# Row stages with the weights stationary in halves of 64 columns and 66 rows moving, and conditioning sums made as columns

### What is the reference?

```python
mod = (silu(c) @ ada_w + ada_b).reshape(B, 6, 1024)      # c: (1, 1024), ada_w: (1024, 6144)
sh1, sc1, g1, sh2, sc2, g2 = [mod[:, j] for j in range(6)]
h = rmsnorm(x) * (1 + sc1) + sh1                         # x: (1, 512, 1024)
u = h @ w_in                                             # 1024 x 7328
o_a, o_b, o_c = rwkv7(u_rw), hgrn2(u_hg), mla(u_mla)     # 512 columns each
gates = sigmoid(u_gate).reshape(B, S, 3, 1024)
y = gates[:, :, 0] * (o_a @ proj_a) + gates[:, :, 1] * (o_b @ proj_b) + gates[:, :, 2] * (o_c @ proj_c)
x = x + g1 * (y @ w_out)                                 # w_out: 1024 x 1024
h = rmsnorm(x) * (1 + sc2) + sh2
u = causal_conv3(h @ ffn_w_up) + conv_b                  # ffn_w_up: 1024 x 5632
x = x + g2 * ((silu(gate) * val) @ ffn_w_down)           # ffn_w_down: 2816 x 1024
out = rmsnorm(x) * final_norm_w
```

### What was edited?

Row stages: the weights become stationary in halves of 64 columns (two side by side in the array), and the 66 rows (64 own and 2 ahead) move. The results have features on the partitions, so the turns of y, of the normed rows and of the w_up tiles go; instead x is turned once ahead of the end of the attention, the sum of squares over features is a product with ones, and the residual and the gate of the last stage are laid out as rows by 16 small products. The tiles q, o, cq and the rwkv tiles that only own rows need are made for 66 (67) rows instead of 128 (130), in the same halves. Conditioning sums: for each slice of 128 features, each block of 128 columns of ada_w is stationary in four tiles of 32 columns, and one column of c moves; this gives the sums as columns and does away with the second product. Two tiles of w_up are computed together, and the copies of the w_up tiles by ScalarE go.

```diff
-OWN_COLS, HALO_COLS = 256, 128
-COLS = OWN_COLS + HALO_COLS
-KEPT = OWN + STRIP
+OWN_COLS = 256
+COLS = 4 * ROWS
+UNSEEN = W - ROWS
...
+            def halves_of_blocks(o, w, moving, first, last, m=64):
+
+                n, blocks = moving.shape[-1], len(w)
+                for c in range(blocks):
+                    for e in range(P // m):
+                        q = pe.matmul(o[m * e:m * e + m, n * c:n * c + n], w[c][:, m * e:m * e + m], moving,
+                                      start=first and c == 0, stop=last and c == blocks - 1)
                 return q
+
+            def block_columns(w, c0, n):
+
+                return [w[:, c0 + P * c:c0 + P * (c + 1)] for c in range(n)]
...
+                elif kind == "ada":
+                    for k in range(k0, k1):
+                        if k == 0:
+                            pe.wait_ge(sem(landed[g][0]), landed[g][1])
+                        q = halves_of_blocks(o, block_columns(by_k(g)[:, k, :], 0, 2), cond[:, k:k + 1], k == 0, k == depth - 1, STRIP)
                 elif kind in ("rw_window", "q", "o", "cq"):
-                    t0 = 0 if kind == "rw_window" else HALO
                     if k0 == 0:
                         pe.wait_ge(sem(landed[g][0]), landed[g][1])
                         pe.wait_ge(sem("h_window"), 1)
                     for k in range(k0, k1):
-                        q = pe.matmul(o[:, 0:HALO + W - t0], by_k(g)[:, k, m0:m1], hwin[:, k, t0:], start=k == 0, stop=k == depth - 1)
-                elif kind == "ada":
-                    q = row_sums(g, o)
-                elif kind == "mod":
-                    pe.wait_ge(*freed(tile_at["ada", g]))
-                    row = sums[:, ada_no[g] % 2, :]
-                    if 12 <= ada_no[g] < 20:
-                        for m in range(2):
-                            q = pe.matmul(o[:, m:m + 1], row[:, P * m:P * (m + 1)], ones[:, 0:1], start=True, stop=True)
-                    else:
-                        half = ada_no[g] % 2
-                        pe.matmul(o[OWN * half:OWN * (half + 1), 0:OWN_COLS], ones[:, 0:OWN], row, start=True, stop=True)
-                        for m in range(2):
-                            x = 2 * half + m
-                            q = pe.matmul(o[STRIP * x:STRIP * (x + 1), OWN_COLS:COLS], ones[:, 0:STRIP],
-                                          row[:, P * m:P * (m + 1)], start=True, stop=True)
+                        q = halves_of_blocks(o, [by_k(g)[:, k, m0:m1]], hwin[:, k, 0 if kind == "rw_window" else 1:], k == 0,
+                                             k == depth - 1)
...
-                    paired = kind == "up" and kn == 2
-
-                    def columns(w, c0, c1):
-
-                        if not paired:
-                            return w[:, c0:c1]
-                        c = m0 + c0 if c0 < OWN_COLS else 512 + m0 + c0 - OWN_COLS
-                        return w[:, c:c + c1 - c0]
-
-                    def operands(k):
-
-                        w = by_k(g + k // kn)[:, k % kn, :]
-                        if kind == "proj":
-                            v = outs[:, 4 * (arg // 2) + k, :]
-                            return v[:, W - OWN:W], v[:, R0 - W0:R0 - W0 + STRIP], w
-                        if kind == "gate":
-                            v = hwin[:, k, :]
-                            return v[:, HALO + W - OWN:HALO + W], v[:, HALO + R0 - W0:HALO + R0 - W0 + STRIP], w
-                        v = (YT if kind == "out" else H2T)[:, k, :]
-                        return v[:, 0:OWN], v[:, OWN:KEPT], w
-
                     for k in range(k0, k1):
                         if k % kn == 0:
                             pe.wait_ge(sem(landed[g + k // kn][0]), landed[g + k // kn][1])
-                        own, _, w = operands(k)
-                        for h in range(2):
-                            pe.matmul(o[OWN * h:OWN * (h + 1), 0:OWN_COLS], own, columns(w, OWN_COLS * h, OWN_COLS * (h + 1)),
-                                      start=k == 0, stop=False)
-                    for k in range(k0, k1):
-                        _, halo, w = operands(k)
-                        for x in range(4):
-                            q = pe.matmul(o[STRIP * x:STRIP * (x + 1), OWN_COLS:COLS], halo, columns(w, P * x, P * (x + 1)),
-                                          start=False, stop=k == depth - 1)
-                        if paired:
-                            if arg % 2 and k in (1, 3, 5):
-                                q.then_inc(sem("first_half"), 1)
-                        elif k == 3 and depth == KD:
+                        if kind == "proj":
+                            moving = outs[:, 4 * (arg // 2) + k, W - ROWS:W]
+                        elif kind == "gate":
+                            moving = hwin[:, k, 1:]
+                        else:
+                            moving = Y[:, k // 4, ROWS * (k % 4):ROWS * (k % 4 + 1)]
+                        q = halves_of_blocks(o, block_columns(by_k(g + k // kn)[:, k % kn, :], 0, 4), moving, k == 0, k == depth - 1)
+                        if k == 3 and depth == KD:
...
-            def open_row(g):
+            def open_columns(g):
 
                 b, half = g // 2, g % 2
                 if g == 0:
                     pe.wait_ge(sem("small_set"), 2)
                 if b >= 2:
-                    pe.wait_ge(sem("mod_row_copied"), b - 1)
+                    pe.wait_ge(sem("mod_read"), b - 1)
                 pe.wait_ge(sem(landed[g][0]), landed[g][1])
                 for k in range(4):
-                    q = pe.matmul(ps[b % 2][STRIP * k:STRIP * (k + 1), :], condw[:, 4 * half + k, :], by_k(g)[:, k, :],
-                                  start=half == 0, stop=half == 1)
-                q.then_inc(sem("mod_row"), 1)
-
-            def mod_col(b):
-
-                if b >= 2:
-                    pe.wait_ge(sem("mod_read"), b - 1)
-                if b == 1:
-                    pe.wait_ge(sem("small_read"), 3)
-                pe.wait_ge(sem("mod_row_copied"), b + 1)
-                for m in range(4):
-                    q = pe.matmul(ps[6 + b % 2][:, m:m + 1], OPEN_SUMS[:, b % 2, P * m:P * (m + 1)], ones[:, 0:1], start=True, stop=True)
-                q.then_inc(sem("mod_col"), 1)
+                    q = halves_of_blocks(ps[b % 2], block_columns(by_k(g)[:, k, :], 0, 4), cond[:, 4 * half + k:4 * half + k + 1],
+                                         half + k == 0, half + k == 4, STRIP)
+                q.then_inc(sem("mod_column"), 1)
 
             for d in range(KD):
                 x_tile(d)
             pe.wait_ge(sem("xt_copied"), 5)
-            for b in range(len(OPEN_BLOCKS)):
-                open_row(2 * b)
-                if b:
-                    mod_col(b - 1)
-                if b >= 2:
+            for g in range(2 * len(OPEN_BLOCKS)):
...
+            pe.wait_ge(sem("ld_rows"), 16)
+            for k in range(KD):
+                q = pe.transpose(ps[6 + k // 4][:, ROWS * (k % 4):ROWS * (k % 4 + 1)], XROWS[0:ROWS, P * k:P * (k + 1)],
+                                 ident[0:ROWS, 0:ROWS])
+            q.then_inc(sem("rows_turned"), 1)
...
-            for p in range(2):
-                pe.wait_ge(sem("rows_in"), p + 1)
-                turn_block(ps[2 + p][:, 0:4 * KEPT], Y[:, p, :], 0).then_inc(sem("rows_turned"), 1)
...
+                for c in range(4):
+                    for e in range(2):
+                        q = pe.matmul(ps[6][64 * e:64 * e + 64, 0:ROWS], ones[:, 0:64], SQUARED[:, half, ROWS * c:ROWS * (c + 1)],
+                                      start=half + c == 0, stop=half + c == 4)
...
+            def up_products(first_tile, n):
+
+                g0 = tiles[tile_at["up", first_tile]][2]
+                kn, width = groups[g0][2:]
+                for k in range(KD):
+                    g = g0 + k // kn
+                    if k % kn == 0:
+                        pe.wait_ge(sem(landed[g][0]), landed[g][1])
+                    if first_tile == 0 and k % 4 == 0:
+                        pe.wait_ge(sem("h2_ready"), k // 4 + 1)
+                    w = by_k(g)[:, k % kn, :]
+                    for t in range(n):
+                        if k == 0 and first_tile + t >= 4:
+                            pe.wait_ge(sem("conv_read"), first_tile + t - 3)
+                        blocks = block_columns(w, 256 * t, 2) + block_columns(w, width // 2 + 256 * t, 2)
+                        q = halves_of_blocks(ps[2 + (first_tile + t) % 4], blocks, H2[:, k // 4, ROWS * (k % 4):ROWS * (k % 4 + 1)],
+                                             k == 0, k == KD - 1)
+                        if k == KD - 1:
+                            q.then_inc(sem("u_ready"), 1)
+                    if k % kn == kn - 1 and k < KD - 1:
+                        q.then_inc(sem("up_part"), 1)
+
+            up_products(0, 2)
+            pe.wait_ge(sem("diagonals"), 1)
+            for b, src in ((7, X1), (1, DIAG)):
```

(73 more changed lines are left out.)

226 lines of the change are left out of this document (70 added, 156 removed).

### Where does the old version spend its time?

The page is one execution under the profiler, slowest core; times in us unless marked ns, Lnnn a source line. Parts: engine busy times, 40 slices in busy tenths (PEclk is TensorE's granted clock), DMA queues, the critical chain, the costliest instruction groups (busy, mean ns, idle before and its releaser), DMA issues.

```text
span 556.4 us, 15026 instructions; the slowest of 8 cores (545.9 to 556.4 us)
## 1 busy us (share of the span) xinstructions
PE 498.6 (90%) x6712; PEld 350.2 (63%) x6712; DVE 278.2 (50%) x610; ACT 172.2 (31%) x309; POOL 46.2 (8%) x30
## 2 busy tenths in 40 slices
PE   0798999899998999899889989999899899999993
PEld 0446767677756776577657756667455566777662
DVE  0648575884643354234544572496855221544521
ACT  4264343322331233124222512244654112111110
POOL 0002440330011000200030002000100000000000
PEclk9999999999997999699999989999999999999998
DMA  7999933433287227821693257406669999999992
GB/s 221 332 293 279 224 97 87 140 106 125 78 230 226 78 78 215 242 79 39 191 273 108 74 176 211 149 1 134 204 221 277 323 295 334 298 322 309 340 320 84
DMA packets 87478, 108.70 MB, mean 195 GB/s; under 512 B 11100, under 2 KB 57718, under 8 KB 87415
## 3 DMA queue, kind: packets, MB, share of 16 engines
q1 hardware_dynamic: 86695, 105.52, 62.4%
q10 hardware_dynamic: 720, 2.23, 1.4%
HBM read 107.48 MB, written 0.26 MB: 194 GB/s over the span
## 4 chain that ended last, share of the span: by engine, by line
PE 63%; DMA 12%; DVE 10%; ACT 6%; SPq 5%; issue 3%; DVEq 0%; ACTq 0%
PE bank L672 13%; DMA wring<-in_w_in 8%; PE bank L677 6%; PE bank L619 6%; PE bank L621 5%; PE bank L620 5%; PE bank L628 4%; DMA arena<-in_ffn_w_down 4%; SPq L485 3%; PE bank L603 3%; PE bank L840 2%; PE bank L877 2%; PE bank L856 2%; PE bank L977 1%; SPq L488 1%
## 5 line engine op out<-in xcount | busy, mean ns | idle before, releaser
L619 PE MATMUL bank<-hhi,whi 128*128 128x512 f32 (+1 forms) x152 | 64.3, 423 | 5.0 <-DVEq L1695 4.0
L569 POOL TENSOR_TENSOR wlo<-wring,whi 128x1024 fp32r<-128x1024 f32 (+1 forms) x18 | 42.3, 2356 | 302.2 <-ACT whi L1192 302.2
L621 PE MATMUL bank<-hhi,wlo 128*128 128x512 f32 (+1 forms) x152 | 60.0, 395 | 0.0
L620 PE MATMUL bank<-hlo,whi 128*128 128x512 f32 (+1 forms) x152 | 59.9, 394 | 0.0
L672 PE MATMUL bank<-arena,late 128*64 128x256 f32 x352 | 41.4, 383 | 0.5 <-issue 0.5
L1192 ACT ACTIVATE whi<-wring 128x1024 fp32r<-128x1024 f32 (+1 forms) x19 | 19.2, 1032 | 64.1 <-PE bank L621 30.4
L619 PEld LDWEIGHTS bank<-hhi,whi 128*128 128x128 f32 (+1 forms) x152 | 28.2, 185 | 12.4 <-DVEq L1695 4.6
L672 PEld LDWEIGHTS bank<-arena,late 128*64 128x64 f32 x352 | 24.2, 137 | 13.8 <-issue 3.3
L621 PEld LDWEIGHTS bank<-hhi,wlo 128*128 128x128 f32 (+1 forms) x152 | 28.4, 187 | 6.9
L1783 DVE TENSOR_TENSOR arena<-bank,const 128x256 f32<-128x256 f32 x20 | 8.5, 425 | 47.6 <-PE bank L856 47.6
L620 PEld LDWEIGHTS bank<-hlo,whi 128*128 128x128 f32 (+1 forms) x152 | 28.3, 186 | 4.7
(11 more groups left out here) (359 smaller groups left out, 893.9 us busy)
## 6 DMA issues: line engine op xcount, KB each, us to landing
wring<-in_w_in SPq DMA_DIRECT2D x20, 1024.0 KB, 7.3
wring<-in_ada_w SPq DMA_DIRECT2D x19, 1024.0 KB, 6.9
arena<-in_ffn_w_up SPq DMA_DIRECT2D x36, 512.0 KB, 13.9
wring<-in_w_in SPq DMA_DIRECT2D x16, 512.0 KB, 6.5
arena<-in_ffn_w_down SPq DMA_DIRECT2D x7, 1024.0 KB, 22.9
arena<-in_ada_w SPq DMA_DIRECT2D x5, 1024.0 KB, 13.6
arena<-in_w_out SPq DMA_DIRECT2D x4, 1024.0 KB, 14.5
wring<-in_ffn_w_up SPq DMA_DIRECT2D x8, 512.0 KB, 12.9
```

The lines of the kernel that those rows point to most:

```text
L569: pool.tensor_tensor(split_part(wlo, u, i), by_k(g)[:, :, m0:m1], split_part(whi, u, i).bitcast(F32), ALU.subtract).then_inc(sem("w_lo"), 1)
L619: pe.matmul(o, hi[:, k, :], hhi[:, k, :], start=k == 0, stop=False)
L620: pe.matmul(o, hi[:, k, :], hlo[:, k, :], start=False, stop=False)
L621: q = pe.matmul(o, lo[:, k, :], hhi[:, k, :], start=False, stop=k == depth - 1)
```

### What were the times without the change?

| | before |
|---|---|
| median of 3 runs | 561.59 us (557.1 to 562.54) |
| profiled execution, span of the slowest core | 556.4 us (cores 545.9 to 556.4 us) |
| mean granted TensorE clock of that core | 0.977 |
| PE busy | 498.6 us (90%), 6712 matmul instructions |
| DVE, ACT, POOL busy | 278.2 us (50%), 172.2 us (31%), 46.2 us (8%) |
| DMA | 108.70 MB, mean 195 GB/s |
| chain that ended last | PE 63%, DMA 12%, DVE 10%, ACT 6% |

### What was predicted before the run?

TensorE was taken to bound the kernel up to about 417 us, except in the transfer-filled opening, and the w_up and w_down transfers after that. 561.6 - 9 (kept before 417 us) - 4 (turns and copies dropped) = 548.5 us, range 530 to 570.

### Did it help?

The edit cost 8.4% of the run time.

The changed kernel takes 610.51 us (median of 4 runs, 603.87 to 613.73) against 561.16 us before (median of 4): 1.084 times as long, with a 95% interval of 1.077 to 1.091. One of its runs was disturbed and is left out of the ratio.

A forecast was written before the change was run, and what follows sets the result against it.

The forecast's parts named there:

- gates, projections and half tiles: Before 417 us: nine gate and projection tiles save 18 us, q, o, cq and rwkv tiles 16 us; part becomes scan waits.
- what follows: Between w_out and w_up: the turns and copies dropped there give 4 us.
- The opening gets 1,024 more: Opening: 1,024 more instructions take 26 us or more, beside transfers that take as long; 2 us lost.
- The 16 groups of conditioning sums: Conditioning sums before 417 us: 128 instructions per group at 25 to 30 ns, some 3.5 us each, 56 us; 19 us lost.
- About 30 ns from one row product to the next: Row products, 64 columns stationary and 66 rows moving: 32 took 1.15 us in the trace, so a full tile saves 2 us.
- From 417 us on the transfers bound: w_up and w_down stage: transfers run without a gap at some 320 GB/s, so TensorE savings come back only at the edges.
- The rival: One-column products take 40 ns or lower the granted clock: 46 us more against 13 us kept, about 590 us; slower 0.20.

### Why was the prediction wrong?

The prediction was 548.5 us; the kernel took 610.5 us. The main cause of the loss is that TensorE has to wait for its own instructions. They reach it in portions of 256 (128 products and their 128 weight loads). In a kernel with nothing but such products a portion came every 3.6 us without other transfers and every 7.3 us beside a full DMA, and 128 products with one moving column run in 1.9 us, 128 with 64 columns stationary and 66 rows moving in 3.8 to 3.9 us. The change raised the products from 6712 to 10377 instructions, and the waits for instructions on the chain that ended last from 17 to 91 us. TensorE was busy 19.6 us less and idle 72.6 us more; waits for instructions ahead of the new products alone were 71.1 us: 18.9 us in the opening, 24.4 us from there to the end of the scans, 27.8 us behind it. With the conditioning sums from tiles of 64 columns in place of 32, half their instructions, TensorE had 22 us more of work in them and the kernel still took 20 us less, 590.2 us.

By parts, forecast against the difference of the two profiled executions (53.0 us). The opening is all that lies ahead of the first product of the scans' input tiles, and the scans end with the last such product. The share of the conditioning sums is the difference to a run that had only them as rows again, as before the change:

| part | forecast | measured |
|---|---|---|
| opening | +2 us | +22.5 us |
| conditioning sums between opening and the end of the scans | +19 us | +18.0 us |
| gates, projections and half tiles (q, o, cq and rwkv), less what turns into waits | -34 + 4 us, up to 417 us | +5.6 us, up to the end of the scans |
| what follows | -4 us | +6.9 us |

The two splits do not fall on the same place: the scans of the kernel before end at 364 us, and 58.8 of its 94.6 us of such row products lie ahead of that. Wherever one splits, the saving does not show: both of the last lines are losses. The medians of the eight cores give +21.6, +18.9, +3.7 and +5.8 us.

- "The opening gets 1,024 more, 26 us beside transfers that take as long: 2 us lost." (1,024 one-column products in the opening.) This step failed. The prediction took the pace of a product for all there is, and full transfers as cover. They are the reverse: with the DMA full, a portion of instructions took 7.8 us to come, against 1.9 us to work it off. These waits were 18.9 us. The opening lasted until 69.4 us in place of 46.9 us.
- The 16 groups of conditioning sums behind the opening were to cost 56 us in place of 37 us, 19 us more. The size held, 18.0 us, but by luck. 128 one-column products take 1.9 us, 15 ns each and about half of the 25 to 30 ns assumed, and the waits made up the rest: all 3,072 together had 38.5 us of busy time and 38.4 us of gaps, 25 ns each.
- "About 30 ns from one row product to the next." True of the engine: 1,024 of them took 30.09 us without transfers. The work did shrink by about the 34 us forecast: gates, projections and half tiles kept TensorE busy 62.4 us in place of 94.6 us. That this would arrive in the time, but for 4 us, failed. With the conditioning sums as before and only the row stages changed, the kernel took 570.4 us, 1.2% more than before. Up to the end of the scans these products took 18.7 us less there (58.8 to 40.1 us), and the end came 5.6 us later all the same: TensorE's other work took 11.4 us more, at a granted clock of 0.92 in place of 0.97 (the products of hhi and hlo for the scans, which the change leaves alone, 7 us of it), and its idle time rose by 12.9 us, of which 7.1 us were waits for instructions ahead of the row products. The other 35.4 us of such waits came behind the scans.
- "From 417 us on the transfers bound, so only the edges give." Right as a bound on the gain, wrong as a bound on the loss. A tile of w_up was 96 product instructions and its turn and came every 5.97 us. Afterwards it is 128 instructions, a whole portion, and beside full transfers portions came 7.0 us apart (526.48 to 575.61 us, seven). The w_up tiles went from 66 us (460.3 to 526.4 us) to 75.5 us (502.3 to 577.8 us), with the DMA full in both. But the transfers were no longer what ended last: from 577.8 us on the DMA was at 0.30, while TensorE worked for another 23 us on w_down.
- The rival, a lower clock or 40 ns for a one-column product at about 590 us, named the side and the right products, but for the main part the wrong mechanism (its own terms, 561.6 + 46 - 13 us, give 595 us). With 32 moving columns instead of one the mean clock rose from 0.869 to 0.902 and the time stayed, 609.2 us, as the waits for instructions grew by 7.5 us. The clock is a second cost, and it shows where the supply keeps up: with tiles of 64 columns, one-column products took 54.6 ns each at a clock of 0.50 in the opening and 31.7 ns each at 1.00 later, and the opening still ended 15 us later than before the change.

What stays open is how much of the loss of the row stages is clock and how much supply, and what lowers the clock in the opening: with 64 stationary and 32 moving columns it was 0.85 on six cores and 0.69 on two, and 583.8 us (1.036 to 1.048 times before) can't be told from 590.2 us (1.042 to 1.052).

### What carries over to other kernels?

Count a tiling's instructions as well as its columns. A stretch of small products takes at least the longer of two times: that in which TensorE works them off, and that in which their portions of 256 instructions arrive, here 3.6 us for one with an idle DMA and 7.3 us with a full one. The w_up form that halves the moving columns but takes a third more instructions lost 9 us beside a weight stream. In a trace, "issue" ahead of every 128th product, and packets of 16 KB in the instruction queue, are the sign; fewer and larger products are the remedy, even when they keep the engine busy longer.

### What did the runs show of the hardware that was not expected?

- The instructions come through the DMA too (packets of 16.4 KB in the queue q8), and more slowly beside data: 3.6 us for a portion with an idle DMA, 7.3 us at 311 to 314 GB/s, the same for two quite different streams.
- Products of 32 stationary columns follow one another at 1.9 us for 128, with one and with 32 moving columns (1.88 and 1.94 us), four of them side by side. With 64 stationary columns and one moving column 310 took 14.53 us, at a granted clock of 0.59; 128 took 6.99 us at 0.50 and 64 took 2.03 us at 1.00.
- The granted clock fell in streams with gaps of 1.5 us and more (0.59 for the one-column and 0.62 for the 32-column stream without transfers, 0.50 and 0.54 beside them), and to 0.91 in the 66-row stream with gaps of 2.0 to 3.6 us, which had 1.00 without gaps.
- A lower clock outlasts the stage that had the gaps: in the changed kernel the last products with w_down, unchanged and without gaps, kept TensorE busy for 23.5 us (14.9 + 8.6) at a granted clock of 0.81, where it was 20.0 us (12.9 + 7.1) at 1.00 before.
